# Durations and delays in the plan of a hybrid decoder layer's steps

### What does this kernel compute?

```python
def hybrid_layer(x, gdn_conv, gdn_S, ssm_conv, ssm_h, p):
    h = rmsnorm(x, p['attn_norm_w'])
    proj = h @ p['w_in'].astype(jnp.float32)
    ...
    qkv, gdn_conv_new = causal_conv(qkv_raw, gdn_conv, p['gdn_conv_w'], None)
    ...
    o, gdn_S_new = gated_delta_chunked(q, k, v, g, beta, gdn_S.astype(jnp.float32))
    ...
    y, ssm_h_new = ssd_chunked(xs, dt, A, Bh, Ch, ssm_h.astype(jnp.float32))
    ...
    mix = jnp.concatenate([o, y], axis=-1)
    x = x + mix @ p['w_out'].astype(jnp.float32)
    h2 = rmsnorm(x, p['ffn_norm_w'])
    ff = jax.nn.silu(h2 @ p['w_gate'].astype(jnp.float32)) * (h2 @ p['w_up'].astype(jnp.float32))
    x = x + ff @ p['w_down'].astype(jnp.float32)
    return x, (gdn_conv_new, gdn_S_new, ssm_conv_new, ssm_h_new)
```

### What was edited?

The durations of some fifty kinds of steps are replaced by a table (`TRACED`), the delay from one engine to another (`HOP`) gets other values, each step of ScalarE and VectorE is taken 0.09 us shorter (`DRAIN`), the change of ScalarE's table counts 1.4 us instead of 1.3, and the delay between two steps is worked out by a new function, `lag`: between engines as before, within one engine 0.19 us for four kinds of VectorE's steps and zero otherwise. Before, a dependence within one engine counted the extra delay that stands with it, as in these steps of SyncE, which the change leaves as they are:

The diff, whole:

```diff
@@ -66,7 +66,17 @@
 
 
 
-HOP = dict(pe=0.4, dve=0.2, act=0.2, pool=0.2, sp=0.2, dma=0.2)
+HOP = dict(pe=0.34, dve=0.24, act=0.24, pool=0.2, sp=0.1, dma=0.2)
+DRAIN = 0.09
+TRACED = {('pe', 'fm'): 0.6, ('pe', 'z'): 0.91, ('pe', 'ks'): 0.31, ('pe', 'x'): 0.31, ('pe', 'up'): 0.31, ('pe', 'hu'): 0.5,
+          ('pe', 'o'): 0.46, ('pe', 'y'): 1.78, ('pe', 'fs'): 1.2, ('pe', 'ft'): 0.12, ('pe', 'gram'): 0.95, ('pe', 'qk'): 0.95,
+          ('pe', 'kt'): 0.5, ('pe', 'vt'): 0.5, ('pe', 'qt'): 0.5, ('pe', 'tr'): 0.5, ('pe', 'su'): 0.88, ('pe', 'shu'): 0.88,
+          ('pe', 'sx'): 0.4, ('pe', 'sktok'): 0.2,
+          ('act', 'y'): 0.33, ('act', 'ktq'): 0.45, ('act', 'qtq'): 0.45, ('act', 'fq'): 0.51, ('act', 'sqtq'): 1.0,
+          ('act', 'sktq'): 1.0, ('act', 'sfq'): 1.0, ('act', 'syr'): 0.6, ('act', 'sysq'): 0.6, ('act', 'sc1'): 1.6,
+          ('dve', 'xt'): 0.75, ('dve', 'up'): 0.35, ('dve', 'hu'): 0.42, ('dve', 'hd'): 0.42, ('dve', 'sy'): 5.5,
+          ('dve', 'su'): 1.12, ('dve', 'shu'): 1.12, ('dve', 'yz'): 0.42, ('dve', 'zc'): 0.69, ('dve', 'sme'): 1.13}
+LATE = {('dve', 'tap'): 0.19, ('dve', 'base4'): 0.19, ('dve', 'base8'): 0.19, ('dve', 'base16'): 0.19}
 TURNS = 12
 TIE, FLOOR = 0.1, 300.0
 
@@ -81,6 +91,9 @@
 
     def add(self, eng, step, us, rank, after=(), ring=None, until=None, table=None):
         assert (eng, step) not in self.nodes, (eng, step)
+        us = TRACED.get((eng, step[0]), us)
+        if eng in ('act', 'dve'):
+            us -= DRAIN
 
         if step[0] not in ('fm', 'tap', 'silu', 'z', 'zc', 'ktq', 'qtq', 'lv', 'sks'):
             kind = self.last.get((eng, step[0]))
@@ -89,14 +102,19 @@
             self.last[eng, step[0]] = step
         self.nodes[eng, step] = (us, rank, after, ring, until, table)
 
+    def lag(self, k, d):
+
+        if d[0] == k[0]:
+            return LATE.get((k[0], k[1][0]), 0.0) if d[1][0] == k[1][0] else 0.0
+        return (d[2] if len(d) > 2 else 0.0) + HOP[d[0]]
+
     def edges(self):
 
         users = {k: [] for k in self.nodes}
         for k, n in self.nodes.items():
             for d in n[2]:
                 assert d[:2] in self.nodes, (k, d)
-                lag = (d[2] if len(d) > 2 else 0.0) + (HOP[d[0]] if d[0] != k[0] else 0.0)
-                users[d[:2]].append((k, lag))
+                users[d[:2]].append((k, self.lag(k, d)))
         return users
 
     def lists(self):
@@ -143,7 +161,7 @@
                             continue
                         t = max(t, done[e] + HOP[e[0]])
                 if tab and tab != table:
-                    t += 1.3
+                    t += 1.4
                 key = (int(t * 10.0), first[k], t)
                 if best is None or key < best[0]:
                     best = (key, k, t)
@@ -184,8 +202,7 @@
             free[k[0]] = -late[k]
             ready.remove(k)
             for d in nodes[k][2]:
-                lag = (d[2] if len(d) > 2 else 0.0) + (HOP[d[0]] if d[0] != k[0] else 0.0)
-                at[d[:2]] = max(at[d[:2]], -late[k] + lag)
+                at[d[:2]] = max(at[d[:2]], -late[k] + self.lag(k, d))
                 left[d[:2]] -= 1
                 if left[d[:2]] == 0:
                     ready.append(d[:2])
```

### What did one profiled run look like?

How to read it: one execution, slowest core, us unless ns; L and a number is a source line. 1 busy time by engine, 2 the same in 40 slices (tenths; PEclk the granted TensorE clock), 3 DMA queues, 4 the chain that set the end, 5 groups by cost and what they waited for, 6 DMA issues and landing times.

```text
span 2873.7 us, 57811 instructions; the slowest of 8 cores (2830.3 to 2873.7 us)
## 1 busy us (share of the span) xinstructions
PE 2600.3 (90%) x18963; PEld 1734.2 (60%) x18963; DVE 1481.9 (52%) x3262; ACT 923.1 (32%) x2489; POOL 329.1 (11%) x278
## 2 busy tenths in 40 slices
PE   5799998989999899999779399999999999999997
PEld 4577776777778777777657345544544454445543
DVE  5767766676766567768554223344224422443235
ACT  5735554555556355544321101200000000000004
POOL 3000100100000011201122000101110111101102
PEclk9999998999999999999687789999999999999999
DMA  9634343343253457553576944756854676357643
GB/s 226 136 77 60 73 69 58 64 86 64 56 79 66 55 57 72 55 66 51 127 207 179 200 109 92 107 51 75 88 65 39 74 88 74 35 69 88 74 45 132
DMA packets 517420, 250.47 MB, mean 87 GB/s; under 512 B 364649, under 2 KB 488453, under 8 KB 513418
## 3 DMA queue, kind: packets, MB, share of 16 engines
q0 software_dynamic: 307152, 105.00, 33.9%
q1 hardware_dynamic: 209838, 140.73, 20.1%
q10 hardware_dynamic: 144, 1.05, 0.1%
HBM read 302.02 MB, written 49.71 MB: 122 GB/s over the span
## 4 chain that ended last, share of the span: by engine, by line
PE 77%; DVE 7%; DMA 6%; issue 4%; ACT 4%; SPq 1%; POOL 0%; DVEq 0%; ACTq 0%; POOLq 0%
PE pb L1791 12%; PE pb L1787 12%; PE pb L1799 12%; PE pb L1351 11%; PE pb L1766 4%; PE pb L1303 4%; PE pb L1385 4%; PE pb L1293 3%; PE pb L1287 2%; DMA hn<-st_s 1%; DVE tmb L2341 1%; SPq L3149 1%; PE pb L1517 1%; PE pb L1510 1%; PE pb L1623 1%
## 5 line engine op out<-in xcount | busy, mean ns | idle before, releaser
L1351 PE MATMUL pb<-hT,w 128*128 128x348 bf16 (+1 forms) x2976 | 514.8, 319 | 20.9 <-DVE K L2344 10.7
L1351 PEld LDWEIGHTS pb<-hT,w 128*128 128x128 bf16 x2976 | 290.5, 100 | 161.9 <-issue 26.7
L2341 DVE TENSOR_TENSOR fft<-sil,pb 128x512 bf16<-128x512 f32 x132 | 73.2, 555 | 605.5 <-PE pb L1791 605.5
L2315 ACT ACTIVATE sil<-pb 128x512 f32<-128x512 f32 x132 | 64.8, 491 | 937.0 <-PE pb L1787 937.0
L1791 PE MATMUL pb<-h2t,wu 128*128 128x512 bf16 (+1 forms) x2112 | 364.7, 326 | 0.0
L1787 PE MATMUL pb<-h2t,wg 128*128 128x512 bf16 (+1 forms) x2112 | 364.7, 326 | 0.0
L1799 PE MATMUL pb<-wd,fft 128*128 128x512 bf16 x1584 | 344.0, 379 | 7.8 <-DVE fft L2341 7.1
L2341 DVE TENSOR_TENSOR x<-x,pb 128x512 f32<-128x512 f32 x396 | 269.7, 687 | 79.3 <-PE pb L1799 79.0
L1787 PEld LDWEIGHTS pb<-h2t,wg 128*128 128x128 bf16 x2112 | 179.4, 98 | 168.2
L1791 PEld LDWEIGHTS pb<-h2t,wu 128*128 128x128 bf16 x2112 | 178.9, 98 | 166.1
L1799 PEld LDWEIGHTS pb<-wd,fft 128*128 128x128 bf16 x1584 | 154.1, 98 | 194.2 <-issue 10.3
(11 more groups left out here) (391 smaller groups left out, 3851.6 us busy)
## 6 DMA issues: line engine op xcount, KB each, us to landing
w<-w_in POOLq DMA_DIRECT2D x52, 512.0 KB, 7.4
wg<-w_gate POOLq DMA_DIRECT2D x44, 512.0 KB, 7.2
wu<-w_up POOLq DMA_DIRECT2D x44, 512.0 KB, 10.5
wd<-w_down POOLq DMA_DIRECT2D x11, 2048.0 KB, 19.7
xs<-xin SPq DMA_DIRECT2D x17, 1024.0 KB, 6.0
xs<-xin SPq DMA_DIRECT2D x36, 256.0 KB, 2.9
y<-yb SPq DMA_DIRECT2D x9, 1024.0 KB, 4.0
gbc<-GRd SPq DMA_DIRECT2D x32, 256.0 KB, 3.8
```

The source lines that it names most:

```text
L1351: ins = pe.matmul(b[:, 0:n + 4], W3[:, kc, :], hT3[:, kc, t0:t0 + n + 4], start=(kc == 0), stop=(kc == 15))
L2315: done(act.activation(SIL[c % 2][:, 0:n], PS8.of('gate', fb, ci)[:, 0:n], AF.Silu), 'gate', fb, ci)
L2341: done(dve.tensor_tensor(out, a, b, op), *what)
```

### What were the times without the change?

| | |
|---|---|
| median of three runs | 2886.36 us |
| the profiled execution, its own time | 2875.44 us |
| its span, slowest core (1) | 2873.7 us |
| spans of the 8 cores | 2830.3 to 2873.7 us |
| TensorE busy | 2600.3 us, 90% |
| VectorE busy | 1481.9 us, 52% |
| ScalarE busy | 923.1 us, 32% |
| granted clock of the 8 cores, mean | 0.943 to 0.953 |

### Did it help?

The edit cost 1.3% of the run time.

The changed kernel takes 2913.25 us (median of five runs, 2906.77 to 3077.54); the kernel before 2886.04 us (median of five runs). The ratio is 1.0126 with a 95% interval of 1.009 to 1.0162: about 36 us slower.

A forecast was written before the change was run, and what follows sets the result against it. TensorE was taken to bound the planned part, busy 1051.87 of 1152 us from 216 to 1368 us. The sum was 2886 - 15 - 5 + 5 = 2871 us, range 2835 to 2920 us.

The forecast's parts named there:

- TensorE is not among those that waited for these loads, so there is slack; I charge 5 us.: SyncE's steps waiting for SyncE's own transfers are planned too early, losing 3.5 to 4.0 us of delay; cost 5 us.
- A tenth to a fifth of the 100 us, 15 us: Mixers, 216 to 1368 us: truer delays fill part of TensorE's waits, at most 100 us; gain 15 us.
- I take 5 us: Sample part, 1368 to 1656 us: TensorE idles 79 us, 43.4 us of it one state load's wait; gain 5 us.
- The way to the other side: SyncE's queue, blocked 3.5 us at most of 16 half periods, delays solve and TensorE: 56 us less 15, about 2927 us.

### Why was the prediction wrong?

I forecast 2871 us, 15 us faster, with 2835 to 2920 as the range; the changed kernel took 2913.25 us at the median and is about 36 us slower than before (ratio 1.0126, interval 1.009 to 1.0162). The time lies within the range, and the change went the other way.

**The main cause.** The new plan no longer counts the 3.5 to 4.0 us from a store by SyncE until a load of the same data by SyncE may start. The delta heads' solve makes such a round trip, from VectorE's result to memory and back, before it starts and after it ends, in each of 16 half periods (8 heads, two each). So the plan places the load, and the steps of VectorE and TensorE that need it, as if the data were there at once, and engines that work their list strictly in order wait at that place. With that delay counted again, and all the new durations kept, the kernel took 1.0011 of before: 33 us back. With the order of the changed kernel held as it is, and only the landing taken away (the solve's loads read a buffer of zeros and wait for no store), it took 1.0045, 23 us back, while the order of before gained 2 us from the same edit. In that edit TensorE's wait for VectorE's state update fell from 17.6 to 4.2 us between 200 and 900 us in the changed order, and stayed (12.1 and 11.9 us) in the old one. The two experiments differ in what they hold fixed, and put the cause at 23 and at 33 us of the 36; by their intervals it could be 5 to 47 us. What is left, up to 13 us, has no cause shown.

**"TensorE is not among those that waited for these loads, so there is slack; I charge 5 us."** I set the loss from loads and stores of SyncE, planned too early, at 5 us. This is the step that failed. The slack that the old trace showed was not a property of the kernel: it was there because the old plan had counted the landing and had put the steps late enough. A plan that forgets the delay spends the slack. Taken from the trace of the old order, 5 us, it measured 23 to 33 us. I had seen the hole in the new function and priced it from the wait that the old order had. I had also counted only the waits for one of the solve's three stores, up to 2.6 us each; a wait of the old order for the second, `RFd<-rr`, was up to 4.0 us (11.1 us over 7 places).

**"A tenth to a fifth of the 100 us, 15 us" of gain from truer numbers in the mixers.** The 100 us were TensorE's idle time between 216 and 1368 us. The truer numbers brought none of it in the total: with the landing counted the kernel is at 1.0011 (0.998 to 1.0041). Compared with the old trace at equal work done by TensorE, that kernel was 12.8 us late in the start, 30 us early when the last delta heads run, level again at the end of the projections and 7 us late behind the samples. So the gain in the delta heads was real in that trace and was given back in the SSD heads and on the way to the samples. Why those parts came out worse was not tried. TensorE's granted clock moved the same way: as a mean of the 8 cores it was 0.978 with the landing counted and 0.940 before between 216 and 860 us, and 0.949 against 0.969 between 860 and 1368 us (the changed kernel: 0.965 and 0.958). How much of the gain and of its loss is the clock, and how much fewer waits, no run parts. Nor is it certain that the truer numbers made the gain: the kernel before with one delay of its plan set from 0.40 to 0.39 us, a change without meaning, ran at 0.9948 (0.9914 to 0.9982), 15 us faster.

**"I take 5 us" in the sample part.** TensorE's waits there after, core 0, 0 to 1740 us:

```profile
PE pb L1304 <- DMA hn<-st_s: 26.5, 2, 24.6
...
PE pb L1682 <- DMA sbc<-SCVd: 17.8, 1, 17.8
```

Its wait for the samples' states, 43.4 us on core 1 before, fell to 24.6 at its longest, but a wait of 17.8 us for the samples' B and C rows came up. From the first product with a sample's state to the first of the output projection it is 259.1 us before and 256.7 after, mean of the cores: 2.4 us, half of the term, on one trace each.

**The way to the other side.** I had said that SyncE's blocked queue delays the solve and TensorE waits, for 2927 us at 3.5 us in each of 16 half periods. The mechanism was the one that came, and I gave it too little weight. That its time lies near the measured one (36 us over 2886 us is 2922) is luck: its 56 us for the delay measured 23 to 33, and the 15 us of gains that it took off did not come. One part of it stays open: SyncE waits for its own stores 61.1 us instead of 32.3 between 200 and 900 us, and VectorE 13.7 us for the first load of the solve, in 13 of 13 solves of core 0 (11 to 13 on the others). How much of TensorE's loss comes through what stands behind the blocked queue, and how much through VectorE's own list being too early, no run parts.

**Start.** The changed kernel is also 9.5 us late by the end of the start, before the solve's first load, and it is 12.8 us late there too with the landing counted. So it belongs to the new numbers or to chance. From 0 to 216 us the granted clock was 0.870 in the changed kernel and 0.884 with the landing counted, against 0.909 before (means of the 8 cores); what came first, the clock or the later order, is open.

### What carries over to other kernels?

A delay that a schedule counts leaves slack in the trace, so slack seen in the trace is no argument that the delay may be dropped: take the full length of a lost delay, times the places where the chain is tight, as the upper bound of its price (here 56 us, of which 23 to 33 came), and not the waits of a trace whose plan still counted it. A transfer's landing is no occupancy of the engine that issues it, but a load of what the same engine stored still waits for it, so "same engine, no delay" must not be applied to such a pair. And measure first what a meaningless change to the plan does (here 15 us, from one such change); a difference of that size between two plans shows no cause, while the same order with one latency taken away does, set beside the same edit in the old order.

### What did the runs show of the hardware?

The issues of the changed kernel, core 0, 200 to 900 us (tile, queue, operation and count, KB each, median us from issue to landing):

```profile
NTd<-ntm SPq DMA_DIRECT2D x26, 256.0 KB, 2.3
...
ub<-NTd SPq DMA_DIRECT2D x13, 64.0 KB, 2.7
```

A store and the load behind it are 5.0 us in a row, even though both are issued by one engine. The Trainium skill, page "DMA: Bandwidth & Descriptors", section "Anatomy of one DMA — SWDGE (gpsimd) path", puts about 2 us of a transfer's time down to a fixed cost, most of it the receipt of the write. That is for transfers issued by GpSimd, and these are issued by SyncE; the trace's 2.3 us, with the movement of 256 KB in it, is near it, and no run here parts the receipt from the rest.
